# Transposing transfers from SP for the normalised GLA output of a hybrid decoder layer

**Profile.** One profiled execution on the slowest core, in us unless ns is written; L12 is line 12 of the kernel. 1 busy time (PEld: TensorE's weight loads), 2 busy tenths in 40 slices (PEclk: granted clock), 3 DMA queues, 4 the chain that ended last, 5 costly groups with the idle time before them and its releaser, 6 DMA issues.

```text
span 858.2 us, 17025 instructions; the slowest of 8 cores (855.9 to 858.2 us)
## 1 busy us (share of the span) xinstructions
PE 827.8 (96%) x5704; PEld 469.3 (55%) x5704; DVE 528.4 (62%) x960; ACT 403.6 (47%) x824; POOL 214.7 (25%) x365
## 2 busy tenths in 40 slices
PE   4899999999999999999999999999999999999995
PEld 1446667777765666664444444466664444444542
DVE  3668954776549534574598682177783864346577
ACT  2485444655768305432357644356675830120344
POOL 2610105655220102110275001155632000010032
PEclk9999999999999999999999999999999999999998
DMA  8977734666585998959535969676677349949013
GB/s 215 173 120 143 107 51 65 102 106 111 96 120 85 168 204 154 213 134 203 81 116 148 169 167 195 164 141 107 127 119 178 64 64 190 244 142 161 35 52 146
DMA packets 52824, 115.44 MB, mean 135 GB/s; under 512 B 26162, under 2 KB 30386, under 8 KB 46851
## 3 DMA queue, kind: packets, MB, share of 16 engines
q0 software_dynamic: 17872, 62.96, 48.3%
q1 hardware_dynamic: 34868, 51.39, 19.3%
HBM read 145.95 MB, written 19.65 MB: 193 GB/s over the span
## 4 chain that ended last, share of the span: by engine, by line
PE 90%; DVE 3%; issue 2%; DMA 2%; ACT 1%; POOL 1%; SPq 0%; DVEq 0%; ACTq 0%; POOLq 0%
PE ps L329 51%; PE ps L352 18%; PE ps L340 7%; PE ps L433 4%; PE pst L379 2%; DMA xa<-x_p 2%; PE ps L729 1%; PE ps L632 1%; PE ps L582 1%; PE ps L602 1%; PE ps L601 1%; PE ps L456 1%; PE ps L361 0%; PE ps L403 0%; PE pst L413 0%
## 5 line engine op out<-in xcount | busy, mean ns | idle before, releaser
L329 PE MATMUL ps<-hA,slab 128*128 128x384 bf16 (+1 forms) x1344 | 211.6, 317 | 2.1 <-ACT zr L930 1.4
L329 PE MATMUL ps<-hB,slab 128*128 128x512 bf16 x896 | 198.4, 379 | 0.0
L329 PEld LDWEIGHTS ps<-hA,slab 128*128 128x128 bf16 x1344 | 130.1, 98 | 76.7 <-issue 3.8
L329 PEld LDWEIGHTS ps<-hB,slab 128*128 128x128 bf16 x896 | 86.4, 98 | 102.1 <-issue 2.5
L1368 POOL DMA_DIRECT2D slab<-wslab x52 | 31.0, 599 | 289.7 <-PE ps L329 158.8
L1446 POOL DMA_DIRECT2D rep<-ur x128 | 67.1, 559 | 89.1 <-DVE ur L1173 45.3
L1171 DVE TENSOR_TENSOR ur<-sg,ps 128x384 bf16<-128x384 bf16 (+2 forms) x40 | 23.2, 581 | 60.6 <-PE ps L329 60.6
L352 PE MATMUL ps<-slab,x1T 128*128 128x512 bf16 x256 | 58.5, 379 | 0.0
L329 PE MATMUL ps<-za,slab 128*128 128x384 bf16 (+2 forms) x320 | 58.3, 342 | 0.0
L352 PE MATMUL ps<-slab,mT 128*128 128x512 bf16 x256 | 57.5, 379 | 0.5 <-DVE mT L1302 0.5
L943 ACT ACTIVATE gT<-ps 128x384 bf16<-128x384 f32 (+2 forms) x40 | 20.8, 522 | 79.2 <-PE ps L329 79.1
(11 more groups left out here) (192 smaller groups left out, 1330.7 us busy)
## 6 DMA issues: line engine op xcount, KB each, us to landing
slab<-wslab POOLq DMA_DIRECT2D x46, 1024.0 KB, 14.1
xt<-x_p SPq DMA_DIRECT2D x16, 512.0 KB, 14.1
S0f<-sgla SPq DMA_DIRECT2D x16, 512.0 KB, 12.9
gss<-S0f SPq DMA_DIRECT2D x16, 512.0 KB, 7.0
y_p<-xt SPq DMA_DIRECT2D x15, 512.0 KB, 2.6
xa<-x_p SPq DMA_DIRECT2D x8, 512.0 KB, 14.5
S0b<-sgla POOLq DMA_DIRECT2D x16, 256.0 KB, 8.2
xb<-x_p SPq DMA_DIRECT2D x8, 512.0 KB, 15.7
```

The source lines that it names most:

```text
L329: ins = pe.matmul(p[:, 0:n], lhsT=sl[:, k * 512 + off:k * 512 + off + 128], rhs=src[:, k, c0:c0 + n], start=(k == 0), stop=(k == 7))
```

**Starting point.**

| | before |
|---|---|
| time, median of 3 runs | 859.14 us (858.94 to 859.29) |
| the profiled execution's own time | 859.25 us |
| its span on the slowest core | 858.2 us |
| TensorE busy | 827.8 us (96%) |
| VectorE busy | 528.4 us (62%) |
| ScalarE busy | 403.6 us (47%) |
| GpSimd busy | 214.7 us (25%) |
| hardware queue (SP), share of 16 DMA engines | 19.3% |
| software queue (GpSimd), share of 16 DMA engines | 48.3% |

**Reference program.**

```python
proj = rmsnorm(x, g_pre) @ w_in            # split into q, k, v, z_a, r, glu, z_b, g_a, g_b
o, s_new = gla_chunked(q, k, v, log_a, s0) # gated linear attention, 4 heads, dk 128, dv 256
o = rmsnorm(o, g_gla).reshape(bsz, t_len, GLA_VAL_DIM).astype(x.dtype)
y_a = (o * jax.nn.silu(z_a)) @ w_a_out
u = glu_a * jax.nn.sigmoid(glu_g)
cv, new_buf = causal_dwconv(u, conv_buf, w_dw, b_dw)   # 31 taps
cv = jax.nn.silu(layernorm(cv, g_ln, b_ln))
y_b = (cv * jax.nn.silu(z_b)) @ w_b_out
x = x + (jax.nn.sigmoid(g_a) * y_a + jax.nn.sigmoid(g_b) * y_b) @ w_o
x = x + jax.nn.sigmoid(x @ w_pg) * (p @ w_pe)
```

**Change tried.** For the prompt's chunks the eight TensorE transposes are taken out. SP issues one `dma_start_transpose` a chunk from `on[j % 2]` to a new SBUF buffer `onT[hf]`, ahead of the eight `move_co` transfers of that chunk, and VectorE's product reads this buffer. There is one buffer in each half, so that the transfer of chunk `j` waits for the product of chunk `j - 1`. ScalarE's overwriting of `on` now waits for the transfer two chunks back. Two semaphores are merged into others to make room for the new one. The sample rows are still turned by TensorE.

```diff
+    onT = [over(rT0, 62080, "onT0", [128, 8, 128], BF16, 64128), over(rT0, 28288, "onT1", [128, 8, 128], BF16, 30336)]
...
+    e_on = dsig("d_on")
...
-            def on_tr(j):
-                pe.wait_ge(*a_on.ge(hf, j, 3))
-                rows_tr(on[j % 2], 8, 128, g_on, (hf, j), v_og, hf, j)
+            def o_free(j):
                 ps.give(("o", hf, j, 0), a_on, hf, j, 3)
                 ps.give(("o", hf, j, 1), a_on, hf, j, 3)
...
                 if j:
-                    on_tr(j - 1)
+                    o_free(j - 1)
...
             gb(3)
-            on_tr(7)
+            o_free(7)
...
                 if j >= 2:
-                    act.wait_ge(*g_on.ge(hf, j - 2))
+                    act.wait_ge(*e_on.ge(hf, j - 2))
...
             def og(j):
-                dve.wait_ge(*g_on.ge(hf, j))
+                dve.wait_ge(*e_on.ge(hf, j))
                 if j == 0:
                     dve.wait_ge(*a_za.ge(hf, 7, nb - 1))
                 for c in range(2):
-                    ins = STT(out=za[:, c::2, col(j)], in0=PT[:, c::2, :], scalar=ggla[:, c:c + 1], in1=za[:, c::2, col(j)], op0=ALU.mult, op1=ALU.mult)
+                    ins = STT(out=za[:, c::2, col(j)], in0=onT[hf][:, c::2, :], scalar=ggla[:, c:c + 1], in1=za[:, c::2, col(j)], op0=ALU.mult, op1=ALU.mult)
...
+        def turn_on(hf, j):
+            sp.wait_ge(*a_on.ge(hf, j, 3))
+            if j:
+                sp.wait_ge(*v_og.ge(hf, j - 1))
+            sp.dma_start_transpose(out=onT[hf][:], in_=on[j % 2][:]).then_inc(*e_on.up(hf, j))
...
             for j in range(8):
+                turn_on(hf, j)
                 move_co(hf, j)
```

More of the change, by code:

```diff
@@ L254, in build_program @@
     e_s0f, e_gss = [dsig(f"d_s0f{i}") for i in range(3)], [dsig(f"d_gss{i}") for i in range(2)]
+    e_on = dsig("d_on")
     g_row = sig("mm_row")
-    e_pT, e_css, e_csu, e_gsp, e_tapc, e_pastc = [dsig("d_" + n) for n in ("pT", "css", "csu", "gsp", "tapc", "pastc")]
-    v_acc, v_add = sig("v_acc"), sig("v_add")
+    e_pT, e_css, e_csu, e_gsp, e_pastc = [dsig("d_" + n) for n in ("pT", "css", "csu", "gsp", "pastc")]
+    v_acc = sig("v_acc")
     g_h, g_r, g_V, g_z, g_K, g_Q, g_kdT, g_za = [sig("mm_" + n) for n in ("h", "r", "V", "z", "K", "Q", "kdT", "za")]
@@ L1122, in dve_program @@
             if hf == 0:
-                dve.wait_ge(*e_tapc.ge())
-                dve.wait_ge(*e_pastc.ge())
+                dve.wait_ge(*e_pastc.ge("past"))
                 for k in range(30):
@@ L1225, in dve_program @@
                     t = tokens_s(cv[:, c, :])
-                    TT(out=t, in0=t, in1=accs[:, c, :].rearrange("p (o s) -> p o s", o=4), op=ALU.add).then_inc(*v_add.up(c))
-                    dve.wait_ge(*v_add.ge(c))
+                    TT(out=t, in0=t, in1=accs[:, c, :].rearrange("p (o s) -> p o s", o=4), op=ALU.add).then_inc(*v_acc.up("cv", c))
+                    dve.wait_ge(*v_acc.ge("cv", c))
                 for to, of in zip(parts_t(hf, sq[:, c, :]), parts(hf, cv[:, c, :])):
@@ L1581, in sp_program @@
         sp.dma_start(out=vec[:, 2048:2144], in_=vec_d).then_inc(*e_vec.up("rest"))
-        sp.dma_start(out=tapc[:].rearrange("p c k -> p (c k)"), in_=tapc_d).then_inc(*e_tapc.up())
+        sp.dma_start(out=tapc[:].rearrange("p c k -> p (c k)"), in_=tapc_d).then_inc(*e_pastc.up("taps"))
         sp.wait_ge(*a_enb.ge(0, 1))
-        sp.dma_start(out=pastc[:], in_=sconv[0:512, :].rearrange("(c p) t -> p c t", p=128)).then_inc(*e_pastc.up())
+        sp.dma_start(out=pastc[:], in_=sconv[0:512, :].rearrange("(c p) t -> p c t", p=128)).then_inc(*e_pastc.up("past"))
         for hf in H:
```

**Effect.** New time over old: 1.0024, so close to no change.

| | before | after |
|---|---|---|
| time, median of 20 runs | 859.04 us | 860.59 us |
| ratio to before, 95% interval | 1 | 1.0024 (1.0013 to 1.0034) |
| the profiled execution's own time | 859.25 us | 860.72 us |
| span of the slowest core | 858.2 us | 859.7 us |
| span of the fastest core | 855.9 us | 851.7 us |

The account below looks back on a forecast made before the run. The prediction took TensorE to bound the kernel: 859.1 us less 7.2 us for 16 chunks' turns gives 851.9 us, plus 0.6 us for leaks makes 852.5 us, with a range of 850.8 to 859.5 us.

Parts of the forecast that it names:

- The mechanism of the gain: On TensorE, the chain that ended last loses a chunk's eight turns, 0.45 us, and nothing takes their place on that engine.
- 16 x 0.45 = 7.2 us: Time removed from the path that sets the end: 8 chunks in each of 2 halves, 0.45 us each.
- the size of the transfer: Turned 256 KB transfer, issue to landing: estimated 4 to 6 us from plain transfers of 36 KB (3.0 us) and 256 KB (2.9 us).
- the added work lies off the path: The transfer, if fast enough, and SP's later moves cost the path almost nothing; 0.6 us was added for leaks.
- The allowance of 6.25 us: From complete rows at 615.68 to VectorE's product at 621.93: time for issue and landing before VectorE is held.
- The rival that the prediction named: One buffer, 13 us a transfer: chunks grow from 11.14 to 14.4 us, 905 us in all; chance of slower 0.18.
- VectorE would be late but TensorE mostly not: Case of a transfer between 6 and 9 us in the chunks: VectorE late, TensorE mostly not; no size given.
- SP's later moves of the convolution: SP's eight moves start 3 to 5 us later; expected to cost nothing, or a fraction of a microsecond at a half's end.

**Why the prediction was wrong.**

The mechanism of the gain was right. Taking TensorE's 128 transposes out saves 0.37 to 0.44 us in each undisturbed chunk (11.37 against 11.81 us in the first loop, 10.76 against 11.13 us in the second). With the turns gone from every engine the kernel took 0.9928 of the time before, a gain of 6.2 us (4.8 to 7.6) where 16 x 0.45 = 7.2 us had been summed.

The step that failed is the size of the transfer: "my estimate from them is 4 to 6 us", taken from the landings of two plain transfers, and with it that the added work lies off the path, for which the sum had 0.6 us. The ratios put the cost at 8.2 us (1.0024 of the time before in place of 0.9928). The allowance of 6.25 us between the complete rows and VectorE's product was read rightly, and an unhurried transfer landed after 3.2 us. But the transfers do not run alone. Every second one is issued 5 to 7 us behind a 1 MB weight load of GpSimd (a slab load), and of these 42 in 64 took more than 6.25 us, the longest 13.7 us. A median hides such a pattern. The trace of the kernel before had signs of it: the 64 transfers of 36 KB whose median of 3.0 us was used landed after 2.0 to 6.3 us, and the DMA engines were by turns idle and full (busy tenths in 40 slices, 130 to 250 us):

```profile
DMA to landing us min/median/max: 2.0/3.0/6.3
```

```profile
DMA  0421599960457899608579995074599525120999
```

The Trainium skill, page "DMA: Bandwidth & Descriptors", section "Issuing engines are not separate DMA queues", says that transfers of all engines run on the same 16 DMA engines and interleave; the trace agrees, with the DMA engines full for the 13.7 us of the longest turn.

The main cause of the outcome is that the gain of 6.2 us was given back because the turning transfers meet the slab loads. This cost 8.2 us, in two ways:

- VectorE's product is held. It waited 29.5 us for eight transfers on the slowest core. Most of it fell into idle time, but the longest wait in the second loop's chunks, 7.54 us, stopped TensorE for 4.15 us, and the clock was at half for 6.8 us from within that stop. The transfer behind it stopped TensorE on all 8 cores. When all transfers ran and nothing waited for them, the second loop's loss of 4.2 us (mean core) was gone, and 0.44% (3.8 us) of the kernel's time came back.
- TensorE pauses once in the first loop, near 205 us, without a semaphore, on 7 of 8 cores for 1.1 to 2.0 us. The first loop lost 1.9 us on the mean core, of which 1.4 us in that chunk. When the transfers ran with nobody waiting for them, the pause was 2.0 to 3.9 us on all cores, each time with half clock for 3.4 or 6.8 us, and that chunk took 16.70 in place of 12.66 us; that kernel was 0.52% (4.5 us) slower than the one without turns. So the two losses don't simply add. The pause ends 1.3 to 2.0 us after a 16 KB packet of the instruction queue, which came through about when the turn in flight landed. The Trainium skill, page "Runtime: NRT & Kernel Launch", section "Instruction fetch mechanics", says that a sequencer fetches its next 16 KiB block through a DMA queue of its own, which is mostly hidden; the trace agrees on the block and the queue, and here it was not hidden. That the fetch is the cause rests on this timing; no run changed the fetch alone. A shorter pause, at most 1.1 us, is there on five cores without any transfer.

That the meeting is what costs was shown twice. With the slab loads taken out of the loops all but the first and last transfers of each loop landed in 3.1 to 3.6 us at the median and both kinds of stop vanished from the loops (the kernel as a whole took 3.5% longer, since the slabs then came late). With each slab load split in two and issued when the turn had landed, all transfers and their waits kept, the first loop lost nothing on any core, and the kernel took 0.9972 of the time before in place of 1.0024.

That turning makes the meeting worse was shown by a plain copy of the same bytes with the same waits: the kernel took 0.9946 of the time before, 1.5 us over no transfer at all and not clear of noise, in place of 8.2 us. It has 144 packets in place of 1,056, and landed after 2.4 in place of 3.2 us when alone. The Trainium skill, page "Advanced Engine Details and Errata", section "X-Bar Transpose (TRN2)", says that a transposing DMA is as fast as a regular one. Here the measurement decides: landing alone the turned transfer was 0.8 us slower, behind a slab load up to 2.8 us slower at the median.

The rival that the prediction named, a transfer of 13 us in every chunk that the one buffer makes the pace, did not occur: only one transfer of 16 took over 12 us on any core. The buffer did hold the next transfer behind that one, by 2.3 to 4.7 us on all 8 cores; what that cost was not measured. Also wrong was that with 6 to 9 us a transfer "VectorE would be late but TensorE mostly not". A transfer of 7.9 to 8.6 us stopped TensorE for 1.4 to 2.1 us on four cores, and nothing in the prediction priced what a stop costs in clock, nor the pause near 205 us. Right was that SP's later moves of the convolution cost nothing that shows: with the transfers unread, every interval of the second loop is as quick as without transfers.

Last, the metric. Over 18 runs the mean core of the changed kernel took 856.4 us and the slowest 859.7 us on average. In the kernel before it was 857.3 and 859.5 us over nine runs of one later comparison and 856.7 and 857.9 us over eight of another, and with the turns gone 851.4 and 852.7 us over four. So the mean core gained a little, 0.3 to 0.9 us, and the gap from mean to slowest grew from 1.3 to 2.2 us to 3.4 us. How long a transfer is delayed differs from core to core, and the chip's time is that of the unluckiest one. A prediction from one core's chain leaves that out.

**What to carry to other kernels.**

Work that is moved from a busy engine to a DMA costs its landing time under the traffic of that place, not its median or its best. Set it against each large load that is in flight when it is issued, above all if something on the path waits for it with little allowance, and consider splitting or timing the large load before giving up the move. On several cores, price the spread too: here five of eight cores became faster in the profiled execution, and the time of the chip, which is that of the slowest core, did not.

**What the runs showed of the hardware.**

- TensorE stopped without a semaphore right behind a stretch in which the DMA engines were full (on core 1 a share of 1.22 from 198.0 to 202.8 us). The 16 KB packet of the instruction queue ahead of the pause began at 199.0 to 202.3 us on the cores of the kernel without transfers and at 202.2 to 204.5 us with the same TensorE program and the transfers unread; the pauses were 0 to 1.1 us and 2.0 to 3.9 us, at the same point of the program.
- Around a stop of 1.8 to 4.2 us the granted clock often fell to 0.5 for 3.4 or 6.8 us, although TensorE had work again. On core 0 it fell within the stop of 4.15 us and stayed down for 6.8 us.
- A transposing transfer of 256 KB within SBUF is 1,056 packets, keeps SP 1.2 to 1.5 us to issue and up to 4.2 us where large transfers are before it, and landed after 3.1 to 3.2 us where it met little traffic.
